# Expert weights: all of W1 ahead of W2 in the loop that issues the loads

**Profile.** The page is one execution under the profiler, slowest core; times in us unless marked ns, Lnnn a source line. Parts: engine busy times, 40 slices in busy tenths (PEclk is TensorE's granted clock), DMA queues, the critical chain, the costliest instruction groups (busy, mean ns, idle before and its releaser), DMA issues.

```text
span 1401.0 us, 32897 instructions
## 1 busy us (share of the span) xinstructions
PE 1336.0 (95%) x13669; PEld 560.2 (40%) x13669; DVE 530.4 (38%) x1340; ACT 221.4 (16%) x445; POOL 344.7 (25%) x486
## 2 busy tenths in 40 slices
PE   7999999999699999999999999999999999999993
PEld 3444455555233333333333333333434433333331
DVE  2052453524344433333443333334443333333344
ACT  3052244423001000000000100000000000000002
POOL 2000000023432333222223332222223333222222
PEclk9999999999799999999999999999999999999997
DMA  9310000581999989999999999999999999999953
GB/s 323 113 63 1 27 27 1 186 350 61 370 389 415 419 352 417 415 410 414 414 418 417 414 416 414 412 414 418 416 419 416 414 414 412 411 410 407 410 220 128
DMA packets 62470, 454.04 MB, mean 324 GB/s; under 512 B 15443, under 2 KB 24471, under 8 KB 37868
## 3 DMA queue, kind: packets, MB, share of 16 engines
q1 hardware_dynamic: 40812, 431.92, 74.2%
q0 software_dynamic: 19760, 17.60, 5.9%
q10 hardware_dynamic: 1872, 4.18, 0.9%
HBM read 443.75 MB, written 19.05 MB: 330 GB/s over the span
## 4 chain that ended last, share of the span: by engine, by line
PE 69%; DMA 26%; DVE 2%; ACT 1%; issue 1%; POOL 1%; SPq 0%; DVEq 0%; POOLq 0%; ACTq 0%
PE bank L808 26%; DMA mem<-in_w 25%; PE bank L815 20%; PE bank L549 6%; PE bank L542 6%; PE bank L715 4%; PE bank L640 1%; PE bank L591 1%; PE bank L678 1%; PE bank L630 1%; PE bank L685 1%; PE bank L729 0%; DMA mem<-in_x 0%; PE bank L613 0%; PE bank L664 0%
## 5 line engine op out<-in xcount | busy, mean ns | idle before, releaser
L808 PE MATMUL bank<-mem 128*32 128x512 f32 x6144 | 666.9, 593 | 10.2 <-DVE mem L1492 10.2
L808 PEld LDWEIGHTS bank<-mem 128*32 128x32 f32 x6144 | 192.7, 110 | 464.9 <-issue 459.3
L815 PE MATMUL bank<-mem 128*32 128x256 f32 x6144 | 340.2, 379 | 13.4 <-DMA mem<-in_w 13.4
L815 PEld LDWEIGHTS bank<-mem 128*32 128x32 f32 x6144 | 190.8, 110 | 171.1 <-DMA mem<-in_w 26.3
L1538 DVE TENSOR_TENSOR mem<-bank,mem 128x512 f32<-128x512 f32 x96 | 63.6, 663 | 460.2 <-PE bank L808 460.2
L967 POOL DMA_INDIRECT sum_d<-mem x96 | 152.9, 1593 | 18.3 <-issue 18.3
L1160 ACT ACTIVATE mem<-mem 128x256 f32<-128x256 f32 x96 | 43.2, 450 | 666.2 <-DVE mem L1539 666.2
L955 POOL COPY mem<-mem 128x3 f32 x32 | 6.5, 202 | 566.2 <-issue 566.2
L905 POOL DMA_INDIRECT mem<-hn_d,mem x102 | 106.1, 1041 | 32.5 <-issue 32.4
L1562 DVE TENSOR_TENSOR mem<-bank,mem 128x256 f32<-128x256 f32 x96 | 40.5, 422 | 142.0 <-PE bank L815 142.0
L1166 ACT ACTIVATE mem<-mem 128x256 f32<-128x256 f32 x96 | 48.8, 508 | 267.2 <-DVE mem L1562 267.2
(11 more groups left out here) (205 smaller groups left out, 671.6 us busy)
## 6 DMA issues: line engine op xcount, KB each, us to landing
mem<-in_w SPq DMA_DIRECT2D x192, 2048.0 KB, 25.2
mem<-in_w_in SPq DMA_DIRECT2D x6, 2048.0 KB, 13.2
mem<-in_w_out SPq DMA_DIRECT2D x1, 4096.0 KB, 15.3
mem<-rel_d ACTq DMA_DIRECT2D x8, 448.0 KB, 5.8
mem<-in_x SPq DMA_DIRECT2D x4, 512.0 KB, 5.5
hn_d<-mem SPq DMA_DIRECT2D x4, 512.0 KB, 3.3
sum_d<-mem SPq DMA_DIRECT2D x4, 512.0 KB, 4.4
mem<-sum_d SPq DMA_DIRECT2D x4, 512.0 KB, 5.4
```

The lines of the kernel that those rows point to most:

```text
L808: m = pe.matmul(bank[r][GR * j:GR * (j + 1), :], XT[:, r, k, :], W1[q][:, k, 512 * j:512 * (j + 1)], start=k == 0, stop=k == NK - 1)
L815: m = pe.matmul(bank[3 + r][GR * j:GR * (j + 1), 0:256], ATT[:, r, 2 * f2 + c, :], W2[:, 2 * f2 + c, 256 * j:256 * (j + 1)], start=f2 == 0 ...
```

**Old kernel.**

| what | value |
| --- | --- |
| median of 3 runs (lowest to highest) | 1401.34 us (1401.17 to 1401.45) |
| the profiled execution: its time, its span | 1402.78 us, 1401.0 us |
| TensorE busy | 1336.0 us, 95% |
| share of the chain that ended last: PE, DMA | 69%, 26% |
| `mem<-in_w` loads, 2048 KB each | 192, median 25.2 us from issue to landing |
| one block on TensorE where it waits for nothing: L808 + L815 | 20.60 + 10.36 = 30.96 us |
| block 4, the first in the loop with the other order, begins at | 493.81 us |
| first W2 transfer on the chain | starts at 896.49 us |

**Computes.**

```python
def expert_block(args):
    xb, e = args
    hh = xb @ w1[e] + b1[e]
    x_glu = jnp.minimum(hh[..., ::2], SWIGLU_LIMIT)
    x_lin = jnp.clip(hh[..., 1::2], -SWIGLU_LIMIT, SWIGLU_LIMIT)
    act = x_glu * jax.nn.sigmoid(SWIGLU_ALPHA * x_glu) * (x_lin + 1.0)
    return act @ w2[e] + b2[e]

y = lax.map(expert_block, (xin, block_e)).reshape(P, D)
out = jnp.zeros((T, D), jnp.float32).at[buf_tok].add(y.astype(jnp.float32) * buf_gate[:, None])
```

**Modification.** The loop of SyncE starts with the first pair, the separate code of the first four blocks goes, and in the loop all four parts of W1, each behind its own wait, are issued ahead of the two of W2.

```diff
--- before.py
+++ after.py
@@ -380,7 +380,6 @@
 
     USES = NK // 2 + 2
     LATE = 3
-    EARLY = 2
     STEPS = 9
 
 
@@ -466,29 +465,16 @@
                          ).then_inc(s_w2[f], 16)
 
 
-        for b in range(2 * EARLY):
-            q = b % 2
-            for k in range(NK // 2):
-                sp.wait_ge(s_used, USES * b + k + 1)
-                static_w1(q, k, b + 2)
-            for f in range(2):
-                sp.wait_ge(s_used, USES * b + NK // 2 + f + 1)
-                static_w2(f, b + 1)
-
-
-
-        with sp.Fori(EARLY, pairs) as i:
+        with sp.Fori(0, pairs) as i:
             for q in range(2):
                 e1 = sp.value_load(EMAP[0:1, bass.ds(2 * i + (q + 1), 1)], min_val=0, max_val=E - 1)
                 e2 = sp.value_load(EMAP[0:1, bass.ds(2 * i + (q + 2), 1)], min_val=0, max_val=E - 1)
-                for k in range(NK // 4):
+                for k in range(NK // 2):
                     sp.wait_ge(s_used, 2 * USES * i + (USES * q + k + 1))
                     load_w1(q, k, e2)
                 for f in range(2):
                     sp.wait_ge(s_used, 2 * USES * i + (USES * q + NK // 2 + f + 1))
                     load_w2(f, e1)
-                for k in range(NK // 4, NK // 2):
-                    load_w1(q, k, e2)
 
 
         e1 = sp.value_load(EMAP[0:1, bass.ds(2 * pairs + 1, 1)], min_val=0, max_val=E - 1)
```

**Forecast.** Transfers on a saturated queue were taken to bound the late loop; 10.7 us lost less 5.4 won gave 5.3 us later, leaned a little above, so 1407 us, range 1402.5 to 1412.5.

**Outcome.** New time over old: 1.0044, so close to no change.

The kernel after the change takes 1407.61 us (median of 8 runs, 1407.3 to 1410.13), against 1401.4 us before (median of 8 runs). The ratio is 1.0044, interval 1.0033 to 1.0055: slower by 6.2 us. The profiled execution took 1407.76 us with a span of 1406.0 us.

What follows compares the result with a forecast made beforehand.

Steps and rivals of the forecast that it cites:

- The queue bounds the late loop: Late in the expert loop: the transfer queue is saturated at 415 GB/s and served in order, 32.15 us a block.
- Two parts ahead of W2 cost 10.7 us: In the full queue every W2 stands two 2 MB parts later: 10.7 us lost once, lasting to the end.
- The dry stretch of 5.4 us at block 4 is won back: At the switch into the loop the old order's queue runs dry; the new order fills it, winning 5.4 us.
- leaned above its sum: Sum 5.3 us later at the last W2 wait; nearer 10.7 if the last-landing engine's gap was under the mean.
- The rival: At the hold the last-landing engine idles some 10 us, the parts ride free; about 1401.5 us, chance of same 0.14.

**Why the prediction was right.**

A block of the loop multiplies the tokens of one expert by W1 and then by W2; SyncE loads W1 in four parts and W2 in two, 2 MB each, on one queue. The old order issues two parts of W1, then W2, then the other two parts of W1; the new order issues all of W1 first. In the kernel before, the old order began at block 4, and there SyncE issued nothing from 504.7 to 521.5 us. A load is counted as landed in 16 counts on its semaphore, and the last of them ends it.

The cause: in a transfer queue that is full, W2, on which TensorE waits, was put behind two more 2 MB parts of W1, and each later W2 landed that much later, some 10.5 us; about 4 us of it was paid for by a dry stretch of the queue that the new order filled. The kernel went from 1401.4 to 1407.61 us; 1407 had been forecast.

**The queue bounds the late loop, at the same pace in either order.** This held. The chain's cycle on W2 was 32.15 us a block before and 32.11 after, and the rate from 738 to 890 us was 415 GB/s in both. The loss comes once and not per block: with the old order put back for the last four blocks of loads alone the kernel took 1402.47 us, 5.1 less, where a cost spread over all blocks would give back 1 us.

**Two parts ahead of W2 cost 10.7 us.** This held. With the new order in the first 16 blocks and the old one behind them, which keeps the queue full at block 4 and then sets W2 two parts earlier, the kernel took 1397.74 us, 9.9 less than with the new order throughout and 3.7 less than the kernel before the change. Its last W2 landed 10.86 us sooner after the start of block 4 than with the new order throughout.

**The dry stretch of 5.4 us at block 4 is won back.** This held, over-sized by some 0.5 to 1.7 us. The DMA share there went from 0.89 to 1.01. The stretch was worth 4.87 us by the last landings, 3.7 by the medians, and 4.1 by the two loads around it: the last of the 16 counts of a load lost 4.1 us there and the first 9.0. The mean rate of all transfer engines over two blocks had given 5.4; the forecast had leaned above its sum for just this, that the engine that lands last may have lost less than the mean. With 10.5 lost and 4.1 won the sum is 6.4, beside 6.2 measured.

**The rival: the two parts ride in the gap for nothing, and the time stays.** For that the engine that lands last would have had to be idle some 10 us at block 4. It lost 4.1, and the time rose by 6.2.

**The rest of the diff does nothing that shows.** With the first four blocks' separate code kept and only the order in the loop changed, the kernel took 1407.04 us. The forecast had given this part of the diff no price, and none was missing.

**The size of the gap decides how much the old order is worth.** With the old order from the first block on the kernel took 1405.16 us, 2.4 less than with the new order throughout: the queue had less of a surplus at block 0, ran dry for 7.4 us by the DMA share, and that ate most of what the earlier W2 gives. Started in block 4 (the kernel before) the old order loses 3.7 to 4.9 us to its gap, started in block 16 nothing that shows.

The spans of the two profiled executions differ by 5.0 us only, beside 6.2 by the medians: the profiled execution before took 1402.78 us, 1.4 above its median, and began block 4 0.85 us later than the one after. Counted from there the last landings are 5.99 us apart.

**What to carry to other kernels.**

In a queue that is full and served in order, as here, the place of a load is a price: issue first what the compute waits for next, and hold back what is needed later, but only as long as enough is queued to bridge the hold. A stretch in which the queue runs dry while compute is busy looks free in the chain of waits; in a kernel that ends bound by transfers it comes due later, as far as the transfer engine that lands last was dry too. So read the DMA share in short windows around each change of the order, and then the landings of the two loads around the dry stretch. Time gained in the queue is worth something only if enough compute-bound blocks follow to use it, here 1.19 us a block.

**What was not expected of the hardware.**

A mean DMA share under its full level need not cost anything. In the run that went back to the old order at block 16 the share was 0.76 over 10 us, a loss of 2.5 us by the mean, and the landings around it were 5.41 us apart, as without the pause; there the share stayed at 0.57 or more, while in the kernel before it went to 0.00 for 2 us and cost 3.7 to 4.9 us. The counts on the semaphores show why: some of the transfer engines run ahead of the one that sets the landing, and a gap counts only when that one is dry too. In the kernel before, the first and the last of a load's 16 counts were 5.4 us apart ahead of the pause at 514 to 520 us, 0.4 us just behind it and 15.5 us at the last W2 on the chain. In the run that went back at block 16 they were 13.1 us apart ahead of its pause and 5.0 behind it: the first count lost 8.6 us there and the last nothing. Why the engines drift apart was not looked into.

The Trainium skill says in "DMA: Bandwidth & Descriptors", section "Why a DMA increments its semaphore by 16 and not by 1", that one transfer runs on up to 16 engines that finish independently; the counts of one load 5.4 us apart, and the share that falls over several us, 0.73 to 0.04 from 515 to 520, agree. The same page's section "Queues, rings and completion order" says that each engine takes the descriptors of a ring in order; that two 2 MB parts set ahead of W2 delayed it by 10.86 us, about their share of a 32.1 us block, agrees with that too.

The rate is also no sure sign of a dry queue. In block 0 of the kernel after, from 385 to 395 us, it was 322 GB/s at a DMA share of 1.00, so the gap of the run with the old order from the first block on is sized by the share:

```profile
385.00:395.00 10.00, 10.00 (x148) 4.32 (x144) 9.31 (x23) 1.35 (x3) 0.40 (x2) 1.00 1.00 322
```

What slowed the transfers there was not looked into.
